# Two border columns of a causal convolution: a VectorE addition of 128x2 replaced by two one-column ScalarE activations

### What does this kernel compute?

```
h = rms_norm(x, norm2_g) * (1 + scale2) + shift2
u = causal_depthwise_conv(h @ w_up, conv_w, conv_b)    # 5632 channels
a, g = split(u, 2)
x = x + gate2 * ((silu(g) * a) @ w_down)

causal_depthwise_conv(u, w, b), width 3:
    y[t] = u[t-2]*w[0] + u[t-1]*w[1] + u[t]*w[2] + b
```

### Which lines change?

In half 1 the two halo columns no longer come in as an addition on DVE. `dve_halo` adds the bias to both columns of `halc`, two more additions of 128x44 per layer. `act_evac` in half 1 writes columns 0 and 1 of Y with one activation each, whose bias is the column of `halc` for this channel tile (a per-channel column), and then the other 1022 columns with the usual bias. L1420 is gone. ACT waits once per layer, ahead of half 1, for `halc`. In half 0 nothing changes.

```diff
@@ act_ffn
             r = 2 * l + hf
             e.wait_ge(v_n2.sem, 6 * l + 4 * hf + 2)
+            if hf == 1:
+                e.wait_ge(v_hal.sem, 6 * (l + 1))
@@ act_evac
+        c2 = col(("cw", l), 88 + ch, 1)
         if hf == 0:
             e.copy(halo[:, :, ch], pair(u)[:, 1022:1024])
-        a_y.up(e.activation(Y[:, j % 2, q, :], pair(u)[:, :], AF.Identity, bias=col(("cb", l), ch, 1), scale=col(("cw", l), 88 + ch, 1)))
+        else:
+            for i in range(2):
+                e.activation(Y[:, j % 2, q, i:i + 1], pair(u)[:, i:i + 1], AF.Identity, bias=halc[:, i, ch:ch + 1], scale=c2)
+        a_y.up(e.activation(Y[:, j % 2, q, 2 * hf:1024], pair(u)[:, 2 * hf:1024], AF.Identity, bias=col(("cb", l), ch, 1), scale=c2))
@@ dve_conv
         chain(e, e.scalar_tensor_tensor(Yb[:, 1:1024], ...))
-        if hf == 1:
-            e.tensor_tensor(Yb[:, 0:2], Yb[:, 0:2], halc[:, :, ch], ALU.add)
         v_conv.up(e.scalar_tensor_tensor(Yb[:, 2:1024], ...))
@@ dve_halo
-        e.wait_ge(v_hal.sem, 4 * l + 3)
+        e.wait_ge(v_hal.sem, 6 * l + 3)
         v_hal.up(e.tensor_tensor(halc[:, 0, :], halc[:, 0, :], halo[:, 1, :], ALU.add))
-        e.wait_ge(v_hal.sem, 4 * l + 4)
+        e.wait_ge(v_hal.sem, 6 * l + 4)
+        for i in range(2):
+            v_hal.up(e.tensor_tensor(halc[:, i, :], halc[:, i, :], col(("cb", l)), ALU.add))
+        e.wait_ge(v_hal.sem, 6 * l + 6)
```

### What did one profiled run look like?

How to read it: one execution, slowest core, us unless ns; L and a number is a source line. 1 busy time by engine, 2 the same in 40 slices (tenths; PEclk the granted TensorE clock), 3 DMA queues, 4 the chain that set the end, 5 groups by cost and what they waited for, 6 DMA issues and landing times.

```text
span 1612.7 us, 29096 instructions; the slowest of 8 cores (1597.0 to 1612.7 us)
## 1 busy us (share of the span) xinstructions
PE 1485.2 (92%) x10144; PEld 864.7 (54%) x10144; DVE 1031.5 (64%) x1451; ACT 765.7 (47%) x1201; POOL 792.8 (49%) x628
## 2 busy tenths in 40 slices
PE   1187999999999999999997899999999999999998
PEld 0155777774444444444445677777544444444457
DVE  5354667767777427999225577766777732888745
ACT  3354555664666314566214555656445430455432
POOL 2475554465777444776537544447344441344301
PEclk9998999999999999999999999999999999999999
DMA  9965320007676546675492000002544352644262
GB/s 272 177 164 142 55 46 15 2 14 159 151 151 153 110 102 129 142 149 131 91 157 74 13 2 2 2 2 41 88 79 78 68 90 39 113 78 79 43 171 113
DMA packets 40269, 148.62 MB, mean 92 GB/s; under 512 B 5440, under 2 KB 5824, under 8 KB 38208
## 3 DMA queue, kind: packets, MB, share of 16 engines
q0 software_dynamic: 26304, 90.31, 33.3%
q1 hardware_dynamic: 13392, 54.10, 10.4%
q10 hardware_dynamic: 432, 2.36, 0.4%
HBM read 228.65 MB, written 8.39 MB: 147 GB/s over the span
## 4 chain that ended last, share of the span: by engine, by line
PE 72%; DVE 12%; DMA 5%; issue 4%; POOL 3%; ACT 3%; SPq 0%; DVEq 0%; ACTq 0%; POOLq 0%
PE ps L897 28%; PE ps L692 16%; PE ps L917 11%; PE ps L701 6%; DVE arena L1418 3%; PE ps L976 3%; DMA arena<-ada_w 3%; DVE arena L1421 3%; DVE arena L1420 2%; DMA arena<-w_down 1%; PE ps L830 1%; DMA arena<-ada_t 1%; PE ps L687 1%; PE ps L709 1%; PE ps L850 1%
## 5 line engine op out<-in xcount | busy, mean ns | idle before, releaser
L897 PE MATMUL ps<-arena 128*128 128x512 bf16 x2784 | 604.4, 379 | 3.8 <-DVE arena L1421 3.8
L897 PEld LDWEIGHTS ps<-arena 128*128 128x128 bf16 x2784 | 271.0, 98 | 336.1 <-issue 12.4
L610 POOL TENSOR_TENSOR arena<-arena 128x1024 bf16<-128x1024 f32 x88 | 207.9, 2363 | 277.1 <-ACT arena L1179 277.1
L692 PE MATMUL ps<-arena 128*128 128x384 bf16 (+1 forms) x1792 | 303.7, 322 | 0.7 <-issue 0.7
L1418 DVE SCALAR_TENSOR_TENSOR arena<-ps,arena 128x1023 f32<-128x1023 f32 x176 | 225.0, 1279 | 94.2 <-ACT arena L1171 94.1
L1171 ACT ACTIVATE arena<-ps,arena 128x1024 f32<-128x1024 f32 x176 | 212.7, 1209 | 144.4 <-PE ps L897 143.6
L1421 DVE SCALAR_TENSOR_TENSOR arena<-ps,arena 128x1022 f32<-128x1022 f32 x176 | 224.9, 1278 | 9.6 <-DVE arena L1418 0.5
L692 PEld LDWEIGHTS ps<-arena 128*128 128x128 bf16 x1792 | 173.1, 100 | 90.1 <-issue 5.7
L917 PE MATMUL ps<-arena 128*128 128x512 bf16 x924 | 202.7, 381 | 5.1 <-DMA arena<-w_down 4.5
L1437 DVE SCALAR_TENSOR_TENSOR arena<-ps,arena 128x512 f32<-128x512 f32 (+2 forms) x80 | 50.7, 643 | 217.8 <-PE ps L917 157.3
L917 PEld LDWEIGHTS ps<-arena 128*128 128x128 bf16 x924 | 90.6, 98 | 113.8 <-issue 8.0
(11 more groups left out here) (177 smaller groups left out, 1895.4 us busy)
## 6 DMA issues: line engine op xcount, KB each, us to landing
arena<-w_up POOLq DMA_DIRECT2D x88, 512.0 KB, 5.6
arena<-ada_t SPq DMA_DIRECT2D x48, 512.0 KB, 4.5
arena<-w_down POOLq DMA_DIRECT2D x32, 704.0 KB, 8.5
arena<-w_in POOLq DMA_DIRECT2D x16, 644.0 KB, 18.0
arena<-ada_w SPq DMA_DIRECT2D x16, 512.0 KB, 15.9
arena<-ada_w POOLq DMA_DIRECT2D x32, 256.0 KB, 5.6
outT<-arena SPq DMA_DIRECT2D x7, 1024.0 KB, 4.0
arena<-xT SPq DMA_DIRECT2D x6, 1024.0 KB, 13.5
```

Source lines behind the costliest of these rows:

```text
L610: g_act.up(e.tensor_tensor(actb[:, j, :], Y[:, j % 2, 0, :], Y[:, j % 2, 1, :], ALU.mult))
L692: ins = e.matmul(ps[bank][:, 0:c1 - c0], hT[:, c // 2 % 2, k, 128 * (c % 2):128 * (c % 2) + 128], Win[:, k, c0:c1], start=(k == 0), stop=( ...
L897: ins = e.matmul(pair(u)[:, 512 * tb:512 * tb + 512], wu[:, J % 3, k, 128 * q:128 * q + 128], src[:, k, :], start=(k == 0), stop=(k == KC ...
```

### How long did it take before?

| | us |
|---|---|
| median of 3 runs | 1612.91 (1612.03 to 1614.49) |
| profiled execution, its time | 1613.86 |
| span of its slowest core (7), first to last instruction | 1612.7 |
| spans of all cores | 1597.0 to 1612.7 |
| busy in the span: PE, DVE, ACT, POOL | 1485.2, 1031.5, 765.7, 792.8 |
| loops 0 to 3 begin, core 7 | 377.6, 607.4, 1137.0, 1365.6 |

### What happened to the run time?

New time over old: 0.9962, so close to no change.

| | before | after |
|---|---|---|
| median, us | 1612.98 (5 runs, 1612.03 to 1614.49) | 1607.12 (5 runs, 1604.70 to 1608.88) |
| ratio of the two | | 0.9962, 95% interval 0.9951 to 0.9973 |
| profiled execution, its time | 1613.86 | 1607.12 |
| spans of the cores | 1597.0 to 1612.7 | 1590.1 to 1605.9 |

The change makes the kernel 6.1 us faster (0.0038 x 1613), with 4.4 to 7.9 inside the interval. The forecast was 1608.5, so 4.4 us, with 6.1 us as its rival without the clock loss; the interval holds both. The slowest core of the profile after is core 3; core 7, which ends 0.2 us earlier, stands beside core 7 of before here.

The account below looks back on a forecast made before the run. DVE, through additions held by POOL, was taken to bound loop 1; PE the other loops. -5.66 - 1.36 + 0.47 + 0.47 + 1.68 = -4.40 us, median 1612.91 to 1608.5; range 1605.0 to 1611.3.

Parts of the forecast that it names:

- its rival without the clock loss: Wait behind loop 3 brings no clock drop; sum -6.08 us, 1606.8; chance 0.33.
- What bounds loop 1: Loop 1: DVE bounds it through 44 held additions; without them 157.60 shrinks to 151.94 us, 5.66 less.
- The hold does not pass on: Loop 1: POOL's hold does not move to DVE's next operation, the convolution, which keeps its usual 1.28 us.
- Tail 1: First down-projection matmul to end of last L610, behind loop 1: 9.38 falls to 8.02, plus 0.47 makes 8.49 us.
- Tail 3: The same stretch behind loop 3: grows by 0.47 us from 8.02 to 8.49, as does PE's wait there.
- The one-column activations: Evacuation on ACT: 0.37 us each, 0.27 with overlap; each chain 0.47 us longer, covered in loops, bare at tails.
- The rule for adding on VectorE: Skill page gives additions to VectorE; set aside for the held addition's 1043 ns; with an unheld one, 0.47 lost per tail.
- The wait at tile 4: Down projection behind loop 1: weight load moves 6.55 us earlier with the last L610; PE waits about 4.3, not 4.53.
- It was run through at the slow clock before and will be again; no change: Tile 4 behind loop 1: its 44 matmuls stay at 11.16 us, where full-speed time is 9.5.
- The rival of a swallowed gain: Behind loop 1: tile 4's load lands when it does now, nothing gained; 1615.1; chance 0.15 shared with a passed-on hold.
- The clock behind the last wait: Behind loop 3: PE's wait grows from 2.02 to 2.49 us, the clock drops, next 22 matmuls cost 1.68 us more.
- The halo's new additions and ACT's wait: `dve_halo`'s two additions of 44 columns and ACT's wait for them, under the first down-projection tiles: costed at nothing.

Follow-up runs that it names:

- Kernel 1: The kernel before without the halo addition L1420 and nothing in its place; 0.9958 of before, 1605.7 us.
- kernel 2: The change made in loop 1 (layer 0) only, loop 3 keeping the addition on DVE; 0.9959 of before.
- kernel 3: The change made in loop 3 (layer 1) only, loop 1 keeping the addition on DVE; 1.0003 of before.
- Kernels 4 and 5: The kernel before, halo kept on DVE: kernel 4, and one with two one-column additions of a per-channel scalar (1611.81 us, one run).
- kernel 4: The kernel before with the halo as a 128x2 DVE operation reading PSUM and halc ahead of the first tap; 0.9954 of before.

### Why was the prediction right, and where it was off?

- **What bounds loop 1.** Right, and shown by kernels 1 to 3: the held additions were DVE's load, DVE was the bound, and with them gone the loop takes 151.94 us, the forecast number. The reading of DVE's rest was wrong, though: 146.29 - 45.9 = 100.4 took off time in which other DVE operations were busy too, and 109.73 us are left. It did no harm, as 5.0 us per step are still below PE's 6.91.
- **The hold does not pass on.** Right: the convolutions take 1283 and 1282 ns.
- **Tail 1.** 8.48 us for a forecast 8.49, in part by luck: the chain's cost was forecast too high (next point), and in this one tile the pair took 0.07 us longer than in the others. Tail 3, forecast 8.49 too, took 8.41.
- **The one-column activations.** Forecast 0.37 us each with 0.27 from start to start; measured 0.348 and 0.25, so the chain is longer by 0.39 (tail 3) and not 0.47. Kernel 1 gives the same from the other side: against a tail with nothing at all, 0.47 to 0.56. The estimate from two shapes of another activation was good. By an estimate from the figures of the Trainium skill (ScalarE: Activation LUTs, What ACT_TABLE_LOAD costs) an activation with two pointer operands and one column costs 373 ns, 280 behind a neighbour; the trace has 348 and 250.
- **The rule for adding on VectorE.** The rule of the Trainium skill (ScalarE: Activation LUTs, Rules for kernel authors) to add on VectorE was set aside on the strength of the 1043 ns. Kernels 4 and 5 keep the addition on VectorE, as the rule has it. Both have loop 1 at 152 us and tails 0.15 to 0.31 us shorter than the change's; the gain in time is shown for kernel 4. What was wrong was the form of the addition, not its engine.
- **The wait at tile 4.** The step "Against it: the load is issued in POOL's program order behind the last L610, so it moves with it", from which came 6.55 us and "a wait of about 4.3 in place of 4.53", held only in part. Counted from the first matmul of loop 1, tile 4 starts 5.38 us earlier and not 6.6, which the prediction had named as a sign of being wrong, and PE waits 5.47 us. The path had left out POOL's own wait for the conditioning row between L610 and the load, and this wait grew from 7.96 to 8.99 us. The growth is of the size of the spread: from the end of L610 to the start of tile 4 the cores of before need 31.7 to 34.7 us, those of after 31.3 to 35.9, and those of kernel 3, whose loop 1 is that of before, 31.2 to 36.2. So the change is not shown to be its cause. "It was run through at the slow clock before and will be again; no change" missed too on core 7: the 44 matmuls took 12.05 us after 11.16. The rival of a swallowed gain fell: L610 and the load moved forward together but for that microsecond.
- **The clock behind the last wait.** This is the term that was mis-sized: "So I take core 3's price", 1.68 us as if certain. The wait did grow from 2.02 to 2.42 us (forecast 2.49), but core 7 of after pays nothing, again a named sign of being wrong, while core 3 of after does. Whether the clock drops is open in this whole range. Over the 13 profiles here, 8 cores each, I count the matmuls as slow when the 22 behind the wait take 6.2 to 6.4 us from their first start to the next group's, and not 4.75. That is so behind 4 of 20 waits between 1.4 and 2.2 us, behind 12 of 24 between 2.2 and 2.65, and behind 6 of 7 longer ones. The shortest wait with the loss is 1.99 us, shorter than core 7's 2.02 before, which had none (kernel 2, core 6, start of the 22 and their stretch, columns as in the earlier trace rows; the row breaks off at 8, as the record of the ninth is missing):

```profile
1526.88 2.36 PE L976 MATMUL ps<-arena 128*128 128x512 bf16 x8 [1.99 <-DMA arena<-w_down]
```

```profile
1526.90:1533.30 6.40, 6.18 (x21) 2.55 (x23) 0.00 (x0) 0.00 (x0) 0.00 (x0) 0.73 1.01 155
```

So at 2.49 the price was to be taken at about half, which as an estimate gives -5.2. And since 4 of the 11 waits between 1.98 and 2.2 paid as well, the kernel before pays it at times, and what the change adds is less still: some 0.2 us, and a sum of -5.9. The measured -6.1 with its interval of -4.4 to -7.9 cannot tell these sums apart; that the forecast of the time came near does not show that the clock term was right.
- **The halo's new additions and ACT's wait** cost nothing that is seen: ACT is idle up to 14.5 us ahead of loop 1's first activation.

The profiles alone overstate the agreement. Of the 7.0 us by which core 7's span fell, 2.1 lie between tile 4 and loop 3, where the change did nothing, though the 44 matmuls there took 0.9 longer. From PE's first matmul behind the down projection to loop 2, cores 1 and 7 of before took 286.5 us and its six other cores 282.4 to 284.3; core 7 of after took 283.1. The comparison of the runs, 6.1 us, is the one to go by.

### What carries over to other kernels?

A VectorE operation of two columns can be the costliest one in a loop: read the mean against the shortest, and when the long ones end with what GpSimd has under way, change its operands (a per-partition scalar or a PSUM input in place of the second SBUF tensor) before moving it to another engine. Such a hold costs only where the engine is the bound, so count it loop by loop; of two equal halves of this edit one gave the whole gain. Then ask which queue the freed time runs into: here weights stood behind unrelated work in GpSimd's order, and behind that work's own wait for its data, and moving two operations gave nearly as much again.

### What did the runs show of the hardware that I had not expected?

- A VectorE operation with two SBUF tensors took 160 to 2351 ns for 128x2, with one SBUF and one PSUM tensor 218 to 221, with one SBUF tensor and a per-partition scalar (128x1) 202 to 215. Of the first kind every one that began more than 3 ns inside a GpSimd multiplication was held to its end (30 of 88, core 7 of before); of the other two kinds 22 of 88 and 118 of 176 began inside one and none was held. That so narrow a boundary divides them was not foreseen.
- Two one-column activations take 0.58 to 0.60 us and 0.66 in the last tile of loop 1; the 0.07 is the difference of the two tails (8.48 and 8.41). Its cause is open.
- Behind a wait of 2.2 to 2.65 us the TensorE clock drops in 12 of 24 cases, and behind one of 1.4 to 2.2 us in 4 of 20, at the same place of the same program.
